# Norm weights spread over the partitions by TensorE, and first loads paced by the landing of earlier ones

### What is the reference?

```
def rmsnorm(x, g):
    xf = x.astype(jnp.float32)
    y = xf * lax.rsqrt(jnp.mean(xf * xf, axis=-1, keepdims=True) + EPS) * g.astype(jnp.float32)
    return y.astype(x.dtype)

def mem_kv(mem, g_mem, w_mem_kv):
    kv = rmsnorm(mem, g_mem) @ w_mem_kv
    k, v = jnp.split(kv, 2, axis=-1)
    ...

def mixer_layer(x, ...):
    h = rmsnorm(x, g_pre)
    proj = h @ w_in
    (pv, pz, q, k, v, o, z, ig, fg, cq, cz, ga, gb, gc) = jnp.split(proj, idx, axis=-1)
    ...
    yc = (cross_attn(cq, mem_k, mem_v) * jax.nn.silu(cz)) @ w_br_mem
    merged = jax.nn.sigmoid(ga) * ya + jax.nn.sigmoid(gb) * yb + jax.nn.sigmoid(gc) * yc
    y = x + rmsnorm(merged @ w_out, g_post)
```

### What does the change do?

The row `g_pre` is loaded as 8 KB into one partition. Four f32 matmuls with a column of ones (K is 1) write it to all partitions in PSUM, and ScalarE and VectorE copy two quarters each into `gbc`. The list of steps is reordered at its start, and two groups of matmuls on zeros ("warm", 5 and 8 of them, no reader) are put after norm 0 and norm 1. Tiles 0 to 2 are loaded at once; every following tile and weight piece waits for the landing of an earlier transfer. The small loads `wg`, `gmb`, `call` and `n0Tf` move to later places.

```
-    s = [("stats", 0), ("stats", 1), ("norm", 0), ("stats", 2), ("norm", 1), ("stats", 3), ("norm", 2)]
-    s += [("cq", 0, 0), ("cq", 1, 0), ("norm", 3), ("stats", 4), ("cq", 2, 0), ("cq", 3, 0), ("stats", 5), ("norm", 4), ("stats", 6), ("norm", 5)]
-    s += [("cq", 0, 1), ("cq", 1, 1), ("stats", 7), ("norm", 6), ("cq", 2, 1), ("cq", 3, 1), ("stats", 8), ("norm", 7), ("cq", 4, 0), ("cq", 4, 1)]
-    s += [("stats", 9), ("norm", 8), ("cq", 5, 0), ("cq", 5, 1), ("stats", 10), ("norm", 9)]
-    s += [("cq", fb, 2) for fb in range(4)] + [("stats", 11), ("norm", 10), ("cq", 4, 2), ("cq", 5, 2), ("stats", 12)]
-    s += [("cq", fb, tg) for fb in (6, 7) for tg in range(3)]
+    s = [("bc",), ("stats", 0), ("stats", 1), ("norm", 0), ("warm", 0), ("stats", 2), ("norm", 1), ("warm", 1), ("norm", 2), ("stats", 3)]
+    s += [("cq", 0, 0), ("cq", 1, 0), ("norm", 3), ("stats", 4), ("norm", 4), ("stats", 5), ("cq", 2, 0), ("norm", 5), ("cq", 3, 0)]
+    s += [("cq", 0, 1), ("cq", 1, 1), ("stats", 6), ("cq", 2, 1), ("cq", 3, 1), ("cq", 4, 0), ("norm", 6), ("stats", 7), ("cq", 4, 1), ("cq", 5, 0)]
+    s += [("norm", 7), ("stats", 8), ("cq", 5, 1), ("norm", 8)]
+    s += [("cq", fb, 2) for fb in range(3)] + [("stats", 9), ("cq", 3, 2), ("norm", 9), ("cq", 4, 2), ("stats", 10), ("cq", 5, 2), ("cq", 6, 0), ("norm", 10), ("stats", 11)]
+    s += [("cq", 6, 1), ("cq", 6, 2), ("stats", 12)] + [("cq", 7, tg) for tg in range(3)]
...
+                    if kind == "bc":
+                        pe.wait_ge(s_or, 1)
+                        pe.wait_ge(s_gr, 16)
+                        for c in range(4):
+                            b = take(("bc", c), nxt())
+                            pe.matmul(ps[b][:], lhsT=orow[:], rhs=grow[:, c * 512:(c + 1) * 512], start=True, stop=True).then_inc(s_full[b], 1)
+                    elif kind == "warm":
+                        b = take(step, nxt(), 0, 0)
+                        pe.wait_ge(s_or, 2)
+                        for c in range((5, 8)[step[1]]):
+                            pe.matmul(ps[b][:], lhsT=wz[:, 0:128], rhs=wz[:], start=True, stop=True)
...
                 queue = list(wkeys)
-                pool.wait_ge(s_gbc, 16)
+                pool.wait_ge(s_xt[0], 16)
                 w_load(queue.pop(0))
                 pool.wait_ge(s_xt[1], 16)
                 w_load(queue.pop(0))
-                pool.wait_ge(s_xt[2], 16)
+                pool.wait_ge(s_xt[3], 16)
                 w_load(queue.pop(0))
+                pool.wait_ge(s_xt[0], 32)
+                w_load(queue.pop(0))
+                pool.wait_ge(s_xt[1], 32)
+                w_load(queue.pop(0))
+                pool.wait_ge(s_W[2], 16)
+                w_load(queue.pop(0))
+                pool.wait_ge(s_xt[2], 32)
+                w_load(queue.pop(0))
+                pool.wait_ge(s_xt[3], 32)
                 w_load(queue.pop(0))
                 pool.dma_start(out=wg[:].rearrange("p k n -> p (k n)"), in_=wg_d).then_inc(s_wg, 16)
-                pool.wait_ge(s_xt[1], 32)
-                w_load(queue.pop(0))
-                w_load(queue.pop(0))
-                pool.wait_ge(s_xt[0], 48)
-                w_load(queue.pop(0))
-                w_load(queue.pop(0))
...
-                x_load(0)
-                sp.dma_start(out=gbc[:], in_=g_pre.partition_broadcast(128)).then_inc(s_gbc, 16)
-                for t in range(1, 4):
+                sp.dma_start(out=grow[:], in_=g_pre).then_inc(s_gr, 16)
+                for t in range(3):
                     x_load(t)
+                sp.wait_ge(s_xt[2], 16)
+                x_load(3)
+                paced = {4: (s_W[0], 16), 5: (s_W[1], 16), 6: (s_W[3], 16), 7: (s_W[4], 16), 8: (s_W[5], 16), 9: (s_xt[0], 48), 10: (s_W[6], 16)}
...
                         if t + 4 < 19:
+                            if t + 4 in paced:
+                                sp.wait_ge(*paced[t + 4])
                             sp.wait_ge(s_hn, t + 1)
                             x_load(t + 4)
-                        if t == 4:
+                        if t == 5:
+                            for c in range(4):
+                                sp.wait_ge(*full(("bc", c)))
                             sp.dma_start(out=gmb[:], in_=g_mem.partition_broadcast(128)).then_inc(s_gbm, 16)
+                        elif t == 6:
                             sp.dma_start(out=call[:], in_=c_all).then_inc(s_csp, 16)
```

More of the change, by code:

```diff
@@ L290, in build @@
         gmb = at_("gmb", 110592, [128, 2048], F32)
+        grow = at_("grow", 110592, [1, D], F32); orow = at_("orow", 57344, [1, 128], F32)
+        wz = at_("wz", 118784, [128, 512], BF16)
         kvf = [at_("kvf%d" % i, 110592 + 1024 * i, [128, 256], F32) for i in range(8)]
@@ L339, in build @@
         s_full = sems("full", 8); s_drn = sems("drn", 8)
-        s_csp = sem("consts"); s_cpl = sem("consts_bf"); s_gbc = sem("gbc"); s_gbm = sem("gbm"); s_id = sem("ident"); s_wg = sem("wg")
+        s_gr = sem("g_row"); s_or = sem("one_row"); s_csp = sem("consts"); s_cpl = sem("consts_bf"); s_gbc = sem("gbc"); s_gbm = sem("gbm"); s_id = sem("ident"); s_wg = sem("wg")
         s_W = sems("w", 8); s_xt = sems("xt", 4); s_sq = sem("sq"); s_std = sem("std"); s_rs = sem("rs"); s_hn = sem("hn")
@@ L545, in _ @@
                     kind = step[0]
-                    if kind == "norm":
+                    if kind == "bc":
[9 more added lines that the diff above has]
+                            pe.matmul(ps[b][:], lhsT=wz[:, 0:128], rhs=wz[:], start=True, stop=True)
+                    elif kind == "norm":
                         t = step[1]
@@ L892, in _ @@
                     kind = step[0]
-                    if kind == "stats":
+                    if kind == "bc":
+                        for c in (0, 2):
+                            b = bank(("bc", c))
+                            act.wait_ge(*full(("bc", c)))
+                            act.copy(out=gbc[:, c * 512:(c + 1) * 512], in_=ps[b][:]).then_inc(s_drn[b], 1)
+                    elif kind == "stats":
                         t = step[1]
@@ L1268, in pool @@
                     assert npl[0] == pool_done(fb)
+                dve.memset(orow[:], 1.0).then_inc(s_or, 1)
+                dve.memset(wz[:], 0.0).then_inc(s_or, 1)
                 dve.memset(onesb[:], 1.0).then_inc(s_ones, 1)
@@ L1274, in _ @@
                     kind = step[0]
-                    if kind == "stats":
+                    if kind == "bc":
+                        for c in (1, 3):
+                            evac(("bc", c), gbc[:, c * 512:(c + 1) * 512])
+                        for c in range(4):
+                            dve.wait_ge(*drained(("bc", c)))
+                    elif kind == "stats":
                         t = step[1]
@@ L1281, in _ @@
                             dve.wait_ge(*full(("norm", t - 2, 1)))
-                        dve.wait_ge(s_gbm if t in (9, 10) else s_gbc, 16)
+                        if t in (9, 10):
+                            dve.wait_ge(s_gbm, 16)
                         dve.scalar_tensor_tensor(out=hn[t % 2][:], in0=xt[t % 4][:], scalar=st[:, t % 4, 2:3], in1=gmb[:] if t in (9, 10) else gbc[:],
@@ L1541, in _ @@
                         if n == 0:
-                            dve.wait_ge(s_gbc, 32)
+                            dve.wait_ge(s_gbc, 16)
                         dve.wait_ge(*full(step))
```

### What does the profiler show before the change?

The page is one execution under the profiler, slowest core; times in us unless marked ns, Lnnn a source line. Parts: engine busy times, 40 slices in busy tenths (PEclk is TensorE's granted clock), DMA queues, the critical chain, the costliest instruction groups (busy, mean ns, idle before and its releaser), DMA issues.

```text
span 2240.5 us, 36958 instructions; the slowest of 8 cores (2220.6 to 2240.5 us)
## 1 busy us (share of the span) xinstructions
PE 2142.0 (96%) x13296; PEld 1157.2 (52%) x13338; DVE 793.6 (35%) x1554; ACT 630.7 (28%) x1020; POOL 119.6 (5%) x220
## 2 busy tenths in 40 slices
PE   3999999999999999999998987999999999999998
PEld 2666554544444444544444444556666666666543
DVE  3422421146243743246232654732221212222225
ACT  4444331045322542046312742211111111111112
POOL 0100001100000000000000010000000000000000
PEclk9999999999999999999999998999999999999999
DMA  9989849947785878467764498764343344343646
GB/s 242 238 181 200 164 106 166 166 125 249 248 232 162 226 264 247 93 185 221 256 181 86 163 208 211 203 167 98 63 75 66 67 69 73 62 70 58 157 88 244
DMA packets 84687, 357.24 MB, mean 159 GB/s; under 512 B 10258, under 2 KB 18194, under 8 KB 62866
## 3 DMA queue, kind: packets, MB, share of 16 engines
q0 software_dynamic: 39552, 139.64, 36.2%
q1 hardware_dynamic: 40210, 197.94, 25.6%
q10 hardware_dynamic: 4752, 17.30, 2.5%
HBM read 395.45 MB, written 95.29 MB: 219 GB/s over the span
## 4 chain that ended last, share of the span: by engine, by line
PE 83%; DMA 10%; DVE 3%; issue 2%; ACT 2%; DVEq 0%; SPq 0%; POOL 0%; ACTq 0%; POOLq 0%
PE ps L510 73%; PE ps L869 5%; DMA s_KV<-ckT 3%; DMA s_W<-w_kv 2%; DMA Cs<-s_C0f 2%; DMA s_xt<-xm 1%; PE ps L517 1%; PE ps L764 1%; PE ps L803 1%; PE ps L809 1%; PE ps L676 1%; DMA s_W<-w_out 1%; DVE s_C0f L1480 1%; DVE s_sA L1237 1%; DMA s_W<-w_in 1%
## 5 line engine op out<-in xcount | busy, mean ns | idle before, releaser
L510 PE MATMUL ps<-s_hT,s_W 128*128 128x384 bf16 x4608 | 790.8, 329 | 12.2 <-DVE s_hT L1291 8.8
L510 PEld LDWEIGHTS ps<-s_hT,s_W 128*128 128x128 bf16 x4608 | 450.6, 98 | 314.1 <-issue 25.9
L510 PE MATMUL ps<-s_W,s_hT 128*128 128x512 bf16 x2304 | 522.1, 382 | 10.6 <-DMA s_W<-w_in 9.4
L510 PEld LDWEIGHTS ps<-s_W,s_hT 128*128 128x128 bf16 x2304 | 221.3, 98 | 280.1 <-issue 29.2
L1480 DVE SCALAR_TENSOR_TENSOR s_C0f<-s_C0f,s_dsall,ps 128x512 f32<-128x512 f32 x256 | 174.1, 742 | 186.9 <-PE ps L809 186.3
L510 PE MATMUL ps<-s_W,s_hp 128*128 128x512 bf16 x1024 | 225.8, 379 | 0.0
L883 ACT ACTIVATE s_bs<-ps 128x384 bf16<-128x384 f32 x144 | 70.6, 490 | 547.5 <-PE ps L510 547.5
L1528 DVE TENSOR_TENSOR s_bt<-ps,s_bs 128x384 f32<-128x384 f32 x96 | 53.5, 557 | 324.2 <-PE ps L510 324.2
L510 PEld LDWEIGHTS ps<-s_W,s_hp 128*128 128x128 bf16 x1024 | 98.4, 98 | 118.8 <-issue 4.5
L1564 POOL DMA_DIRECT2D s_W<-w_in x112 | 62.8, 564 | 1596.2 <-PE ps L510 1471.8
L510 PE MATMUL ps<-s_yTm,s_W 128*128 128x384 bf16 x768 | 132.6, 326 | 0.0
(11 more groups left out here) (238 smaller groups left out, 1452.8 us busy)
## 6 DMA issues: line engine op xcount, KB each, us to landing
s_C0f<-sC SPq DMA_DIRECT2D x64, 1024.0 KB, 6.5
Cs<-s_C0f SPq DMA_DIRECT2D x64, 1024.0 KB, 7.2
s_W<-w_in POOLq DMA_DIRECT2D x96, 512.0 KB, 8.1
s_W<-w_in POOLq DMA_DIRECT2D x16, 2048.0 KB, 17.0
s_hp<-hps ACTq DMA_DIRECT2D x32, 512.0 KB, 6.1
s_xt<-xm SPq DMA_DIRECT2D x9, 1024.0 KB, 18.5
s_xt<-xp SPq DMA_DIRECT2D x8, 1024.0 KB, 11.9
s_KV<-ckT POOLq DMA_DIRECT2D x16, 512.0 KB, 18.7
```

Of the source, the lines that this page charges most:

```text
L510: ins = pe.matmul(out, lhsT=lhs[n], rhs=rhs[n], start=(n == 0), stop=(n == len(lhs) - 1))
```

### What were the times without the change?

| what | value |
|---|---|
| time, median of 3 | 2241.38 us |
| time of the profiled execution | 2242.02 us |
| its span, slowest core (6) | 2240.5 us |
| spans of the eight cores | 2220.6 to 2240.5 us |
| TensorE busy | 2142.0 us (96%) |
| TensorE's mean granted clock, core 6 | 0.987 |
| chain that ended last: TensorE, DMA | 83%, 10% |
| TensorE busy, 0 to 20, 20 to 40, 40 to 60 us | 1.86, 9.90, 13.30 us |
| DMA share in the same stretches | 0.87, 1.02, 0.99 |

### What did the forecast say?

The prediction took the first 200 us to be bound by how soon token tiles and weight pieces reach the core. Its terms, 8 + 2 + 1.5 - 3.5, gave 8 to 9 us off: 2232.5 us, 8 times in 10 between 2223 and 2243.

### Faster or slower?

Run time stayed within half a per cent, up by 0.37%.

The changed kernel takes 2253.48 us (median of 8 runs) and the kernel before, in the same runs, 2243.94 us: the ratio is 1.0037, with a 95% interval of 1.0019 to 1.0055. It is slower. The profiled execution took 2252.58 us, its longest span 2250.7 us (core 7). In two later measurements, both on one chip, the unaltered change stood at 1.0053 [1.0037, 1.0069] and 1.0026 [1.0007, 1.0044]. Every median here is one of all executions of a kernel, while ratios, intervals and the medians called "undisturbed" leave out those in which one half of the chip ran at a clearly lower clock.

A forecast was written before the change was run, and what follows sets the result against it.

The forecast's parts named there:

- Tiles 1 and 2 land about 4 us earlier, the first projection starts near 26 us: Kernel start: without the 1 MB norm-weight spread and with tile 2's copy ahead of tile 3's norming, first projection 8 us earlier.
- The warming groups give up to 3 us: First two projection groups, 8.28 us where a later pair takes about 5.3: warming matmuls may hold the clock; 2 in sum.
- The gap ahead of 57 us may close partly: TensorE ahead of 57.01 us: 3.86 us of idle plus transposes may shrink by 1 to 2 us; 1.5 in the sum.
- TensorE is full from about 57 us on: First 200 us: TensorE idles only before about 57 us, its waits for normed tiles there adding up to 26.1 us.
- 3 to 4 us are given back to full DMA from 150 to 200 us: 150 to 200 us, DMA share 1.03: TensorE running ahead asks for pieces sooner, so 3 to 4 us lost; 3.5 in sum.
- In the worst case pacing leaves gaps and tiles come late, 2248 us: Tiles 6 to 8 and later weights: three outstanding transfers leave gaps in a DMA-bound stretch, ending near 2248 us; slower 0.09.

### Why was the prediction wrong?

The forecast was 2232.5 us, faster with a chance of 0.62; the kernel came out 0.37% slower, at 2253.48 us against 2243.94.

**The main cause is the order of the steps, not the loads.** In the changed list the statistics of tiles 7 to 10 (ScalarE's sums of squares) stand only one or two projection groups (16 matmuls of TensorE each) ahead of the transposes that need the normed tile. From the start of the statistics to the normed tile it takes 5.4 us (1.9 us of squares, three short steps, 2.35 us of VectorE's scaling), one group takes 2.6 us. So TensorE waits four times: 3.3 us for each of tiles 8 and 9, which have one group between, and 0.7 us for each of tiles 7 and 10, which have two. That is 8.0 us in sum, on every core, and about 1 us once more for a copy; the kernel before waits for nothing between 60 and 120 us. With only the statistics of tiles 7 to 11 moved up the list, and everything else of the change kept, the kernel took 2243.4 us where the changed one took 2248.9 and the kernel before 2244.7 on the same chip (undisturbed medians; by the ratios 0.9994 and 1.0026, some 7 us apart). That is the whole loss on that chip. On another chip, with the row spread and the old loads in both, the new list took 2243.4 us and the old one 2235.4 (undisturbed). With the old list and the new loads it was 2237.3 us where the kernel before took 2237.4. With the new list and the old way of loading, the 8.0 us stood there unchanged on all eight cores.

Point by point:

- **"Tiles 1 and 2 land about 4 us earlier, the first projection starts near 26 us": right.** Tile 2's statistics began at 17.17 us and not at 21.73, and the first projection at 24.62 us and not at 33.83. These are single cores; in the mean over the eight the first projection came 7.3 us sooner, where 8 were forecast.
- **"The warming groups give up to 3 us" (the sum had 2): mostly not.** The first two projection groups took 5.36 us on two cores of the profiled execution and 6.8 to 8.0 us on the other six; before the change it was 6.6 to 8.3 us. In the mean that is 6.8 us against 7.5, and it was no steady gain.
- **"The gap ahead of 57 us may close partly": right, and too small.** All waits of TensorE in the first 60 us, those of the start with them, fell from 34.9 us to 17.7 us on the traced cores. At the transposes of tile 6 (61.43 us, 63.79 before) TensorE had nine groups behind it and not six; at 2.6 us a group it was some 10 us ahead.
- **"TensorE is full from about 57 us on": this is the step that failed.** It was read from the kernel before and carried over to another list. Half of the change was a new list, and the prediction followed it only at its head, where tile 2's copy moves ahead of tile 3's norming; what the list did behind that point was put at nothing. There the lead of 10 us was lost, and 4 us more (5 in the mean over the cores). On the traced core the twelve groups and five tiles between the transposes of tile 6 and the end of the 21st group need about 37 us of work and took 50: 9.1 us are waits, and about 4 us the slower clock behind them (four groups took 13.38 us, where four took 10.56 before).
- **"3 to 4 us are given back to full DMA from 150 to 200 us": did not come.** TensorE's waits for weight pieces from 120 to 200 us went from 3.6 to 6.4 us on the traced cores (4.3 for w_kv, 2.1 for w_in), but in the mean over the eight cores they are 3.6 us before and 4.4, 2.7 and 3.8 us in three traces of the changed kernel. TensorE asked later here, not sooner. Where it did ask sooner, with the row spread and the old list, the mean was 3.2 us with the old loads and 2.8 with the new. Nor was DMA full all the way in the kernel before: its share was 0.86 from 80 to 100 us and 0.76 from 120 to 150.
- **"In the worst case pacing leaves gaps and tiles come late, 2248 us": the right side by the lesser cause.** With the row spread and the old list in both, paced loads cost 2.5 us by the end of the 21st group (the next weight piece was asked for at 105.3 and not at 102.7 us) and 1.9 us of the undisturbed time. The chance of 0.09 for slower was far too low for a change that touches the order in which five engines work. That 2248 us lies nearer to the measured time is luck: it stood for a cause that weighs a quarter to a third of the true one.

The mechanism of the wait is that an engine can't pass a step that isn't ready. ScalarE stood idle for 5.00 us waiting to copy out a projection group, with the statistics of tile 9 next in its list, while its whole wait for tiles between 20 and 120 us was 1.1 us. Tile 9 had been asked for 32 us before, and no tile of that core took more than 18.2 us to land. The Trainium skill says the same in "PSUM — Partial Sum Buffer", section "Engine vs sequencer instructions": the queues of ScalarE, VectorE and GpSimdE are strictly first in, first out. The trace agrees, by those 5.00 us.

The waits also cost what came behind them. Behind the wait for tile 8, of 3.30 us, the 16 transposes still took 1.05 us, but from 77.4 to 83.0 us the granted clock was 0.50, which is the lower of its two levels, 1.2 and 2.4 GHz. Behind the wait for tile 9, of 3.29 us, it was 0.50 at once, and the 16 transposes took 1.86 us and not 1.06. From 80 to 100 us it was 0.83 in the mean. The Trainium skill, "TensorE: Matmul & The Clock Gate", section "What's actually happening", puts it as the throttled state being the default and activity releasing it; the trace agrees, with the mean 1.00 in that stretch before, when TensorE had no gap in it.

What is not settled: whether the row spread is worth anything in the time. Alone with the warming groups it brought TensorE 4 to 5 us ahead at 107 us, but the time was 2235.5 us against 2237.5, with a ratio of 1.0014 [0.9974, 1.0054]. At the last weight load it was still 3.5 to 6.7 us ahead. But the trace of the kernel before is from other runs, in which that kernel takes 4 to 6 us more, so how much of this lead is the chip's these runs can't tell.

### What carries over to other kernels?

When a change reorders a list that several engines walk, go through the whole new list and count, for each step, how much work the consumer has between the producer's place and its own: here 5.4 us of statistics and norming needed more than two groups of 2.6 us between; two groups left a wait of 0.7 us and one group a wait of 3.3 us. Do the same for every other engine on the way: in the kernel with the statistics moved up, VectorE's copy of tile 8 came to stand behind the norming of tile 9, and TensorE waited 3.6 us for that copy. A rule "engine X is full here" belongs to the old order and must be worked out again for the new one. A faster start is worth nothing until the next stretch that can run dry has been checked with the producer's place in it.

### What did the runs show of the hardware?

In all ten profiles each two neighbouring cores (0 and 1, 2 and 3, and so on) hold one that is 10 to 30 us longer than the other, and which of them it is changes from run to run: cores 1, 3, 4 and 6 in the first trace of the kernel before, cores 0, 2, 5 and 7 in that of the changed one. The difference isn't there at the start. In the kernel before, between the means of the longer and the shorter cores, it is 1.2 us at 86 us, 10.8 us at 341 us and 14.5 us at 426 us, and 17.5 us at the last weight load. Between 200 and 450 us core 6, the longer one, shows this wait, and core 7 beside it has none for transfers:

```profile
PE ps L676 <- DMA s_KV<-ckT: 7.7, 3, 3.4
```

The other longer cores wait there for 7.2 to 8.4 us, the shorter ones for 0 to 0.9 us. That is over half of the 13 us by which the two sides drift apart between 86 and 426 us.

Since the metric is the slowest core, it always holds the longer side of a pair. Why one of the two falls behind was not tried.

The f32 matmuls with one row of weights are not cheap: four of 512 columns kept TensorE busy for 7.16 us, from 2.90 us on. They cost nothing that reached the first projection. ScalarE, which copies their result, began the statistics of tile 0 at 8.92 us though the tile was there by 7.84; but tiles 1 and 2 waited for their own landing (0.72 and 0.98 us), and TensorE had no tile to transpose before 14.08 us.
